# A weight stream in transfers of three units instead of two, with a ring of four slots that grows by five

**Profiler page.** One profiled execution on the slowest core, in us unless ns is written; L12 is line 12 of the kernel. 1 busy time (PEld: TensorE's weight loads), 2 busy tenths in 40 slices (PEclk: granted clock), 3 DMA queues, 4 the chain that ended last, 5 costly groups with the idle time before them and its releaser, 6 DMA issues.

```text
span 563.2 us, 9367 instructions; the slowest of 8 cores (558.2 to 563.2 us)
## 1 busy us (share of the span) xinstructions
PE 493.9 (88%) x3238; PEld 287.9 (51%) x3238; DVE 272.3 (48%) x479; ACT 141.8 (25%) x259; POOL 20.8 (4%) x20
## 2 busy tenths in 40 slices
PE   1579999999999999999989896899999999776563
PEld 0246666676767676544444352366636653224342
DVE  1054454636483777367576757444371317562101
ACT  1143230404232221223336574222240100001001
POOL 0021010101011010000000000000000000000000
PEclk9999999999999999999989999999999999999998
DMA  7999999999999998987899999998999999999991
GB/s 204 330 339 333 346 328 318 321 297 327 341 337 337 345 315 248 313 283 258 263 308 296 308 299 311 347 337 282 307 329 339 344 328 342 341 335 346 336 326 64
DMA packets 26028, 174.72 MB, mean 310 GB/s; under 512 B 3136, under 2 KB 3584, under 8 KB 6400
## 3 DMA queue, kind: packets, MB, share of 16 engines
q1 hardware_dynamic: 24064, 166.65, 89.5%
q10 hardware_dynamic: 1920, 7.47, 4.3%
HBM read 173.59 MB, written 0.52 MB: 309 GB/s over the span
## 4 chain that ended last, share of the span: by engine, by line
PE 65%; DMA 16%; SPq 6%; DVE 5%; issue 4%; ACT 3%; POOL 0%; DVEq 0%; ACTq 0%; POOLq 0%
PE ps L620 14%; PE ps L677 13%; PE ps L666 10%; DMA raw_more<-in_stream 10%; PE ps L582 8%; DMA raw<-in_stream 6%; SPq L535 6%; PE ps L740 3%; PE ps L729 3%; PE ps L672 2%; PE ps L754 2%; PE ps L832 1%; PE ps L852 1%; PE ps L637 1%; DVE small L1136 1%
## 5 line engine op out<-in xcount | busy, mean ns | idle before, releaser
L620 PE MATMUL ps<-raw,own 128*64 128x512 f32 x448 | 110.6, 611 | 4.1 <-DMA raw<-in_stream 2.0
L582 PE MATMUL ps<-raw,small 128*2 128x256 f32 x768 | 57.0, 401 | 17.2 <-DMA raw<-in_stream 17.2
L677 PE MATMUL ps<-w,hi 128*128 128x512 f32 x192 | 62.5, 407 | 0.2 <-issue 0.2
L666 PE MATMUL ps<-hi,w 128*128 128x290 f32 x256 | 57.2, 315 | 4.6 <-POOL w L563 4.0
L666 PEld LDWEIGHTS ps<-hi,w 128*128 128x128 f32 x256 | 41.5, 193 | 21.1 <-issue 21.1
L620 PEld LDWEIGHTS ps<-raw,own 128*64 128x64 f32 x448 | 27.3, 136 | 46.4 <-issue 43.8
L921 ACT COPY ada_rows<-ps 128x256 f32<-128x256 f32 x24 | 8.9, 373 | 147.5 <-PE ps L582 147.5
L677 PEld LDWEIGHTS ps<-w,hi 128*128 128x128 f32 x192 | 34.2, 188 | 17.7 <-issue 11.4
L666 PE MATMUL ps<-lo,w 128*128 128x290 f32 x128 | 38.5, 301 | 0.0
L677 PE MATMUL ps<-w,lo 128*128 128x512 f32 x96 | 37.7, 393 | 0.0
L1251 DVE TENSOR_TENSOR ckv<-ps,ckv 128x1024 f32<-128x1024 f32 x21 | 25.6, 1221 | 21.8 <-PE ps L677 21.6
(11 more groups left out here) (270 smaller groups left out, 731.9 us busy)
## 6 DMA issues: line engine op xcount, KB each, us to landing
raw<-in_stream SPq DMA_DIRECT2D x128, 1024.0 KB, 12.6
raw_more<-in_stream SPq DMA_DIRECT2D x23, 1024.0 KB, 29.9
x<-in_x SPq DMA_DIRECT2D x8, 772.0 KB, 14.0
w_uk<-in_w_uk ACTq DMA_DIRECT2D x1, 2048.0 KB, 15.6
w_uv<-in_w_uv ACTq DMA_DIRECT2D x1, 2048.0 KB, 15.2
bias_bc<-in_bias_bc ACTq DMA_DIRECT2D x15, 128.0 KB, 7.8
blob<-in_blob SPq DMA_DIRECT2D x1, 640.0 KB, 14.4
kpe_raw<-in_w_kpe SPq DMA_DIRECT2D x1, 512.0 KB, 15.7
```

The costliest lines, as they stand in the source:

```text
L582: ins_ = mm(ps[32 * k:32 * k + 2, bank, 0:MC], silu_c[:, 4 * a + k, :], unit(u)[:, k * MC:k * MC + MC], start=a == 0, stop=a == 3)
L620: ins_ = mm(ps[row:row + OWN, bank, :], tokens[:, k, :], unit(u)[:, k % 2 * N:k % 2 * N + N], start=k < 2, stop=k >= 2 * UNITS_OF[kind, c] ...
L666: ins_ = mm(ps[:, b + half, 0:HALF], wk[:, w_part, col:col + P], h[x_part][:, rows], start=kk == 0 and n == 0, stop=kk == 1 and n == 2)
L677: ins_ = mm(ps[:, b + t, :], h[x_part][:, rows], wk[:, w_part, kk * N:kk * N + N], start=kk == 0 and n == 0, stop=kk == 1 and n == 2)
```

**Starting point.**

- time, median of 3 runs: 569.12 us
- the profiled execution: 564.76 us, span of its slowest core 563.2 us
- TensorE matmul busy: 493.9 us (88%)
- VectorE, ScalarE, GpSimd busy: 272.3, 141.8, 20.8 us
- DMA: 174.72 MB, mean 310 GB/s, 26028 packets

**Computes.**

```python
shift, scale, gate = split(silu(c) @ w_ada + b_ada)
h = rmsnorm(x, norm_g) * (1 + scale) + shift            # 512 latent tokens; the same for 256 context tokens
c_q, c_kv, k_pe, gate_a, q_s, k_s, v_s, gate_b, mg_a, mg_b = split(h @ w_in + b_in)
a = latent_attention(rmsnorm(c_q) @ w_uq, rmsnorm(c_kv) @ w_ukv, k_pe)   # dense, 8 heads
b = windowed_attention(q_s, k_s, v_s, sink)                              # |i-j| <= 128, 16 heads
y = (sigmoid(mg_a) * ((a * silu(gate_a)) @ w_branch_a)
     + sigmoid(mg_b) * ((b * silu(gate_b)) @ w_branch_b)) @ w_out
return rmsnorm(x + gate * y, final_g)
```

**Change tried.** Transfers carry three units (12 KB rows). The ring has 4 slots of 3 units, again 12 units. The growth is one slot after the scores (before: two of two units), two after the values, two after the output: 15 units instead of 16. The 302 units make 100 whole groups and a last one of two units, which has a tensor of its own. The loads of `x`, `kpe` and the constants stand before the group that holds the unit they stood before. The tile `gate_wide` moves from 114.75 KB to 206.5 KB. A slot is now loaded again when all three units in it are used or split.

```diff
-GROW = {109: (118.75, "scores"), 110: (206.5, "scores"), 120: (151.5, "values"), 121: (159.5, "values"), 122: (167.5, "values"), 129: (182.5, "out"), 130: (190.5, "out"), 131: (198.5, "out")}
-SLOTS = RAWS // 2 + len(GROW)
+PER = 3
+GROUPS_END = -(-U_END // PER)
+GROW = {72: (114.75, "scores"), 80: (151.5, "values"), 81: (163.5, "values"), 86: (182.5, "out"), 87: (194.5, "out")}
+SLOTS = RAWS // PER + len(GROW)
...
-        raw_more = [at(f"raw_more{g}", GROW[g][0], [P, 2, UNIT]) for g in GROW]
+        raw_more = [at(f"raw_more{g}", GROW[g][0], [P, PER, UNIT]) for g in GROW]
...
-        gate_wide = at("gate_wide", 114.75, [P, 4, 2, 2, OWN])
+        gate_wide = at("gate_wide", 206.5, [P, 4, 2, 2, OWN])
...
                 if HELD_BY[g] is not None:
-                    for v in (2 * HELD_BY[g], 2 * HELD_BY[g] + 1):
+                    for v in range(PER * HELD_BY[g], PER * HELD_BY[g] + PER):
                         if is_kv(v):
                             wait_split(sp, v)
                         if STREAM[v][0] != "ksv":
                             sp.wait_ge(w_used, PLAIN_NO[v] + 1)
...
-                dst = raw[:, 2 * s:2 * s + 2, :] if s < RAWS // 2 else raw_more[s - RAWS // 2][:, :, :]
-                sp.dma_start(dst, ins["stream"][g]).then_inc(raw_full[s], 16)
+                n = min(PER, U_END - PER * g)
+                dst = raw[:, PER * s:PER * s + n, :] if s < RAWS // PER else raw_more[s - RAWS // PER][:, 0:n, :]
+                sp.dma_start(dst, ins["stream"][g] if n == PER else ins["stream_end"]).then_inc(raw_full[s], 16)
...
-            for g in range(U_END // 2):
-                if g in X_BEFORE:
-                    load_x(X_BEFORE[g])
-                if g == 3:
+            for g in range(GROUPS_END):
+                for at_pair, m in X_BEFORE.items():
+                    if PER * g <= 2 * at_pair < PER * g + PER:
+                        load_x(m)
+                if g == 2:
                     sp.dma_start(kpe_raw[:, :, :], ins["w_kpe"]).then_inc(kpe_in, 16)
-                if g == 38:
+                if g == 25:
...
             def wait_raw(u):
-                pe.wait_ge(raw_full[SLOT_OF[u // 2]], 16 * FILL_NO[u // 2])
+                pe.wait_ge(raw_full[SLOT_OF[u // PER]], 16 * FILL_NO[u // PER])
```

More of the change, by code:

```diff
@@ L69 @@
 U_END = len(STREAM)
-assert U_END % 2 == 0
 AT = {x: u for u, x in enumerate(STREAM)}
@@ L269 @@
 RAWS, WS, HS = 12, 4, 3
-GROW = {109: (118.75, "scores"), 110: (206.5, "scores"), 120: (151.5, "values"), 121: (159.5, "values"), 122: (167.5, "values"), 129: (182.5, "out"), 130: (190.5, "out"), 131: (198.5, "out")}
-SLOTS = RAWS // 2 + len(GROW)
+PER = 3
+GROUPS_END = -(-U_END // PER)
+GROW = {72: (114.75, "scores"), 80: (151.5, "values"), 81: (163.5, "values"), 86: (182.5, "out"), 87: (194.5, "out")}
+SLOTS = RAWS // PER + len(GROW)
 SLOT_OF, HELD_BY = [], []
-_ring = list(range(RAWS // 2))
-for _g in range(U_END // 2):
-    _slot = RAWS // 2 + list(GROW).index(_g) if _g in GROW else _ring.pop(0)
+_ring = list(range(RAWS // PER))
+for _g in range(GROUPS_END):
+    _slot = RAWS // PER + list(GROW).index(_g) if _g in GROW else _ring.pop(0)
     HELD_BY.append(max((h for h in range(_g) if SLOT_OF[h] == _slot), default=None))
@@ L280 @@
     _ring.append(_slot)
-FILL_NO = [SLOT_OF[:g + 1].count(SLOT_OF[g]) for g in range(U_END // 2)]
+FILL_NO = [SLOT_OF[:g + 1].count(SLOT_OF[g]) for g in range(GROUPS_END)]
 POOL_COL = 576
@@ L458, in unit @@
         def unit(u):
-            s = SLOT_OF[u // 2]
-            return raw[:, 2 * s + u % 2, :] if s < RAWS // 2 else raw_more[s - RAWS // 2][:, u % 2, :]
+            s = SLOT_OF[u // PER]
+            return raw[:, PER * s + u % PER, :] if s < RAWS // PER else raw_more[s - RAWS // PER][:, u % PER, :]
         def split_of(u):
@@ L887, in split_hi @@
             def split_hi(u):
-                act.wait_ge(raw_full[SLOT_OF[u // 2]], 16 * FILL_NO[u // 2])
+                act.wait_ge(raw_full[SLOT_OF[u // PER]], 16 * FILL_NO[u // PER])
                 kind, _, m = STREAM[u]
@@ L1547 @@
     stream = np.stack([done[k, c][i] for k, c, i in STREAM])
-    stream = stream.reshape(-1, 2, P, UNIT).transpose(0, 2, 1, 3)
+    whole = U_END // PER * PER
+    stream_end = stream[whole:].transpose(1, 0, 2)
+    stream = stream[:whole].reshape(-1, PER, P, UNIT).transpose(0, 2, 1, 3)
     biases = {"cq": b_in[c_q:c_q + N], "gb": b_gb, "ga": b_in[gate_a:gate_a + 1024], "qs": b_in[q_s:q_s + 1024]}
@@ L1581 @@
             columns(b_ada[2 * D:3 * D]), columns(a["kv_norm_g"][0])], axis=1),
-        "stream": stream,
+        "stream": stream, "stream_end": stream_end,
         "w_kpe": w_in[:, k_pe:k_pe + ROPE].reshape(KT, P, ROPE).transpose(1, 0, 2),
```

**Predicted.** TensorE and the core's DMA were taken as almost level bounds, matmuls until 464.38 us, then transfers. Coarser slots +3 us, less about 2 us for a 1% faster rate, gave +1 us: 570 us, range 564 to 576 us.

**Effect.** The edit cost 1.2% of the run time.

The kernel became slower: 576.75 us (four runs, 573.67 to 576.97) against 569.1 us before; the ratio is 1.0125, 95% interval 1.0066 to 1.0183.

A forecast was written before the change was run, and what follows sets the result against it.

The forecast's parts named there:

- Slower is the likeliest side.: Whole kernel: slower by over 0.2% had chance 0.45, faster by over 0.2% 0.37, within 0.2% 0.18.
- A group is freed half a unit later and seen half a unit later, paid about twice: +3 us.: Ring of 12 units: a delay of one unit, 1.6 us, paid at 235 to 335 us and at 464 us.
- the two halves: Memory given back half a unit later and landing seen half a unit later, together one unit, 1.6 us.
- the handover to the DMA at 464 us: Where the chain of waits passes from matmuls to transfers; the 1.6 us delay was to be paid once more here.
- It costs nothing while 6.4 us of slack last, as from 110 to 205 us.: From 110 to 205 us about four units, 6.4 us, landed or being read would hide the 1.6 us delay.
- the prediction's list of stretches in which the DMA leads: The DMA was said to lead from 5 to 110 and 464 to 554 us, 195 us in all.
- matmuls until 464.38: The chain of waits was said to run through matmuls until 464.38, then transfers and the sync engine's queue to 554 us.
- The growth points and the tail hardly move.: Ring growth points and the last two-unit transfer hardly move, so the tail behind the last landing stays; no cost given.
- If longer rows raise the rate by 1%, about 2 us come back.: 12 KB rows moving 1% faster than 8 KB rows would give back about 2 us over the DMA's 195 us.
- The strongest way to the other side: Longer rows raise the rate 3% from 339 GB/s: about 6 us off, less 3 us, 566 us; faster had chance 0.37.

The follow-up runs named there:

- the second chip: The changed kernel, unedited, run on another chip beside the kernel before: 576.85 us against 567.63 us.

**Why the prediction was wrong.**

The main cause is that three units are seen as landed only when all three are there. The ring holds the same 12 units, but each then comes later to TensorE, just where the stream had little in hand. A kernel with transfers and slots of one unit, in which TensorE waits for all three units of a group, took 6.7 us a core more than the kernel before (570.6 against 563.9 us). The whole change, with late release, moved loads and 12 KB rows, cost 8.2 us a core on the same chip (572.1 against 563.9 us), or 9.2 us of the kernel (576.85 against 567.63 us). With the changed kernel's slots, release and placement but each unit landing by itself, 4.0 us a core were left (564.0 against 560.0 us), and TensorE was level with the kernel before up to unit 246.

- **"Slower is the likeliest side."** Right, but the forecast was 570 us, +1 us over 569.1. The median is 576.75 us, outside the range of 564 to 576 us.
- **"A group is freed half a unit later and seen half a unit later, paid about twice: +3 us."** This is the step that failed. The mechanism was right, the size and the places were not. I priced the two halves as one unit and counted two places, the stretch from 235 to 335 us and the handover to the DMA at 464 us. In the first of them almost nothing was lost: in the first profile of the changed kernel TensorE was 6.0 us late at unit 78 and 6.4 us late at unit 174. In the kernel before a unit lands about 7 us or more ahead of its use there. The loss came at four places: the start (TensorE is 2 us late at unit 12), unit 75 (3 to 5 us), unit 180 (2 us) and units 246 to 258 (4 us), where the handover is. About 2 to 3 us came back at the end. With three-unit landing alone the kernel took 574.6 us against 567.6. With a later release alone it took 569.0 us against 564.0, but that release was a whole unit later and not the half unit of the change, so the 5 us are likely too much for the change's own release.
- **"It costs nothing while 6.4 us of slack last, as from 110 to 205 us."** False. That slack was an average from the median landing. What counts is the local one. In the records of the kernel before, unit 76, the first behind 1.11 MB of constants, had landed only 1.1 us before TensorE took it (0.1 to 2.0 us by core). In the changed kernel the constants stand ahead of unit 75. On core 5 of the second chip its matmul waits 3.2 us, and the stretch from 155 to 170 us holds 11.18 us of TensorE work where the kernel before, on core 5, held 15.00. The other thin place, 335 to 360 us, was not in the prediction's list of stretches in which the DMA leads: it said "matmuls until 464.38", but the chain of waits of the kernel before has a transfer of 17.92 us from 334.68 us on.
- **"The growth points and the tail hardly move."** The tail held: on its slowest core either kernel ends about 9 us behind the last landing. The moved loads did not, and I priced none of them. With x and the constants put behind, the changed kernel took 571.3 us against 564.0, an excess of 6.1 us a core instead of 8.2, about 2 us less across two chips. That saving is not beside the price of landing but in part inside it, as a group waits for the load that stands in it or ahead of it.
- **The clock was not in the sum.** Behind the new waits at units 75 and 78 TensorE's granted clock falls for 3.4 us to 0.5, the 1.2 GHz level, on six of eight cores of the second chip; on cores 0 and 4, where the longest wait is 2.6 and 2.8 us, it does not. On core 5 the mean in 155 to 170 us is 0.89, and 1.00 on core 5 before, so the wait of 3.2 us costs up to another (1 - 0.89) x 15 = 1.7 us. With a second wait of 0.6 us that is 5.5 us, which is what TensorE fell back by on that core (2.7 us behind the kernel before at unit 66, 8.2 us at unit 78). The Trainium skill, "TensorE: Matmul & The Clock Gate", Part 1, says that the clock is throttled by default and that activity releases it; this trace agrees, with 0.50 behind the wait. The largest such stretch came at the start, where the first matmul began 5 us late: 0.5 for 10 to 21 us on most cores of the changed kernel and on none before. With the units landing one by one that stretch is gone, and the mean granted clock was 0.993 and not 0.975.
- **"If longer rows raise the rate by 1%, about 2 us come back."** The rate rose by about that much in the tail. From 500 to 545 us, with the DMA engines busy all the time, cores moved 343 GB/s with 12 KB rows, 339 with 8 KB rows and 333 with 4 KB rows on one chip. By an estimate from these, 1.3% of the 90 us from 464 to 554 us is about 1 us. From 5 to 110 us nothing came back: there the slowest core moved 316 GB/s and not 329. The strongest way to the other side, 3% more rate and 566 us, did not come: the rate rose by less than half of that, and the coarser slots cost far more than 3 us. The Trainium skill, "DMA: Bandwidth & Descriptors", Specifications, puts the smallest transfer for line rate at 512 B; the three row lengths here lie above it, and they agree with that to within 3%.
- **What stays open.** How the excess of 8.2 us splits inside the changed kernel depends on the order in which the parts are taken away. Fine landing takes off 4.2 us, and the other 4.0, which appear behind unit 246, are shared by late release, the unit less of growth and the slower rate of 4 KB rows in a way that was not measured. Taken alone the landing costs 6.7 us, with the waits for loads inside a group in it. Several of these differences are taken across chips on which the kernel before itself differs by 3.9 us a core. The step at unit 180 was not isolated.

**What to carry to other kernels.**

A larger transfer in a ring of fixed bytes makes each unit wait for its neighbours twice, at landing and at release, and that comes off the time that the DMA runs ahead. Before merging transfers, look how much more busy DMA engines move with longer rows (1.3% here), and take the slack at its smallest place, behind any extra load in the same queue, not on average. If the slots must be large, three small transfers with a semaphore each into the same slot take half of the loss back (4.2 of 8.2 us a core here).

**What the runs showed of the hardware.**

- Transfers of 512 KB (4 KB rows) moved 333 GB/s in the tail, transfers of 1 MB (8 KB rows) 339 and transfers of 1.5 MB (12 KB rows) 343, as means over cores of one chip with the DMA engines busy all the time. In the span the first two were level: 559.9 and 560.0 us a core. The Trainium skill, "DMA: Bandwidth & Descriptors", Bandwidth, advises batching to at least 1 MiB; with this many transfers queued the gain from it is 2% of the rate.
- In the first profile of the changed kernel the granted clock went to 0.81 in some stretches while TensorE worked. One of them, on the slowest core:

```profile
core 2: us, PE busy (x) PEld busy (x) DVE busy (x) ACT busy (x) POOL busy (x), PEclk, DMA share, GB/s
478.00:490.00 12.00, 11.11 (x45) 3.26 (x42) 9.50 (x16) 0.63 (x1) 0.00 (x0) 0.81 1.01 340
```

The profile of the same kernel on the second chip is as late (by 6.9 us at unit 78 and 13.0 at unit 258, of which up to 2.9 are the chip's) with no such stretch before 530 us, so these are not the cause of the loss. What brings them on was not tried.
